# Expert matrices loaded, waited for and released in quarters of 512 KB

## The chip, the cores and the metric

The kernel runs on one core of one Trainium2 chip. The metric is the time of one execution on the device in microseconds, as the median of several runs; a shorter time is better. A profile of one execution stands beside it and is where all rows below come from.

## The reference

One decoder layer over 256 positions of width 1024, in float32. After a mixer (gMLP, differential attention and stick-breaking attention, gated and projected) comes a grouped top-2 mixture of experts, which is what this change touches:

```python
D_MODEL = 1024; SEQ = 256; N_EXPERTS = 16; D_FF_EXPERT = 512
gate = jnp.sum(jax.nn.one_hot(idx, N_EXPERTS, dtype=jnp.float32) * w[..., None], axis=1)
h = jax.nn.silu(jnp.einsum('td,edf->tef', xt, w1)) * jnp.einsum('td,edf->tef', xt, w3)
h = h * gate[:, :, None].astype(h.dtype)
y = jnp.einsum('tef,efd->td', h, w2)
```

There are 16 experts, each with three matrices (w1 and w3 of 1024 x 512, w2 of 512 x 1024), 2 MB each: 96 MB in all, and every byte is read once. They are by far the largest input.

## The kernel before

The code is written engine by engine, with semaphores by hand; each engine runs its own program, and an order of work for the mixer is written out in a table. The mixer fills the first half of the span. The second half is the expert stage.

**The passes.** The expert stage is a sequence of passes; two passes (`y` = 0 and 1) make a round `m`. The first round is written out, the others are a loop, `expert_pass(m, y)`. A pass gathers rows for two experts into 128 slots and computes, on TensorE, four strips of 32 slots, each with the matrices of its own expert (`strips`, L1682). Its stages are: `w1` (8 row blocks k of the matrix, 64 matmul records), a scatter of the pass before (L1693), `w3` (64 records), one half of the next gather (L1673), the transposes of the product (L1754), the other half, and `w2` (64 records, for two halves b of the output columns). ScalarE and VectorE do the silu, the product and the evictions between these stages. In the trace there are four rounds, so eight passes; below they are passes 0 to 7.

**The slots.** SBUF holds nine slots of 2 MB: two pairs for w1 (`W1_SLOTS`, one for each y), one pair for w2 (`W2_SLOTS`), and for w3 a left slot for each y (`W3_LEFT`) and one right slot (`W3_RIGHT`) for both. So the w1 and the left w3 matrices are loaded two passes ahead, and the right w3 and the w2 matrices one pass ahead: their slot is refilled as soon as the pass before has read it.

**The loads.** SyncE (SP) issues every load of a matrix, in a fixed order, on one queue. Each matrix is split in halves along its 16 KB per partition: `load_half` moves 2048 floats, 8 KB in a row, for each of 128 partitions: 1 MB. TensorE tells with a semaphore that it has read the first half of a slot (`w1_half`, `w3_half`, `w2_half`) and the whole (`w1_done`, `w3_done`, `y_done`); SP waits for it, issues, and goes on to the next wait. Each half has a semaphore for its landing (`w1_in`, `w3_left_in`, `w3_right_in`, `w2_in`), for which TensorE waits before the first matmul that reads it. Eighteen half loads are issued before the routing is known, as the slots of the mixer come free: the left w3 of pass 1, w1, w3 and w2 of pass 0, and w1 of pass 1. The loop of SP begins when the plan of the rounds is there (`planned`). It issues the other 78, in the order in which TensorE frees the slots: w1, right w3, w2, left w3.

Other loads of interest: the mixer's `w_in` chunks lie in rows of 512 floats (2 KB), its `w_up` chunks in rows of 1024 floats (4 KB), and the final gain (L500) is read into 128 partitions in rows of 4 KB, 512 KB in all.

Of the kernel before, what the change touches and what calls it, by code (L numbers as in the profile page):

```python
# [32 lines left out]
def trunk(nc, x, norm_mix_gain, w_in, gmlp_w_s, gmlp_b_s, gmlp_v_gain, diff_lambda, diff_subln_gain,  # L33
# [35 lines left out]
    W1_SLOTS, W2_SLOTS, W3_LEFT, W3_RIGHT, LATE_SLOT = ((7, 6), (2, 4)), (5, 1), (0, 8), 3, 8  # L69
# [73 lines left out]
    with ExitStack() as ctx:  # L143
# [3 lines left out]
        def sem(name):  # L147
            return ctx.enter_context(nc.semaphore(name))
# [7 lines left out]
        def at(name, shape, offset, dt=F32R):  # L156
# [105 lines left out]
        slot_full = [sem(f"slot_full{s}") for s in range(RING)]  # L262
        w1_in = [[sem(f"w1_in{n}{b}") for b in range(2)] for n in range(2)]
        w3_left_in = [[sem(f"w3_left_in{n}{b}") for b in range(2)] for n in range(2)]
        w3_right_in, w2_in = [sem(f"w3_right_in{b}") for b in range(2)], [sem(f"w2_in{b}") for b in range(2)]
        ld_x = [sem(f"ld_x{a}") for a in range(TT)]
# [43 lines left out]
            sem(n) for n in ("sel", "gated", "counts_taken", "filled", "xg_a", "xg_d"))  # L310
        w1_half, w1_done, w3_half, w3_done, w2_half = (
            sem(n) for n in ("w1_half", "w1_done", "w3_half", "w3_done", "w2_half"))
        cols_done, cols_ready, selT_ready, silu_ready, he_ready, he_turned, heT_ready = (
# [3 lines left out]
        y_done, ye_a, ye_d = (sem(n) for n in ("y_done", "ye_a", "ye_d"))  # L317
# [81 lines left out]
        def fills(m, y, i):  # L399

            return 4 * m + 2 * y + i + 5
# [18 lines left out]
        def _(sp):  # L420
            for a in range(TT):
                sp.dma_start(h_sb[:, a, :], x[0, a * P:(a + 1) * P, :]).then_inc(ld_x[a], 16)
            sp.dma_start(gain_rows, norm_mix_gain.rearrange("a (k p) -> (a k) p", p=P)).then_inc(ld_gain, 16)
            def load_half(b, slot, matrix, e, landed):

                part = slice(b * 2048, (b + 1) * 2048)
                sp.dma_start(slot_at(slot)[:, part], matrix[0, e].rearrange("(p k) n -> p (k n)", p=P)[:, part])\
                  .then_inc(landed[b], 16)

            def load_pair(b, slots, matrix, idx, landed):  # L430
                for slot, e in zip(slots, idx):
                    load_half(b, slot, matrix, e, landed)

            for i in range(NC):
                if i == NC - 6:

                    sp.wait_ge(a_ready, TT)
                    for b in range(2):
                        load_half(b, W3_LEFT[1], moe_w3, 2, w3_left_in[1])
                if i >= MIX_RING:  # L440
                    sp.wait_ge(*unit_read(last_unit[i - MIX_RING]))
                dst = ring[:, i % MIX_RING, :].rearrange("p (k n) -> p k n", k=chunks[i].shape[1])
                if i == 0:
                    sp.dma_start(dst[:, :, 0:HALF], chunks[i][:, :, 0:HALF]).then_inc(first_half, 16)
                    sp.dma_start(dst[:, :, HALF:CW], chunks[i][:, :, HALF:CW]).then_inc(slot_full[0], 16)
                else:
                    sp.dma_start(dst, chunks[i]).then_inc(slot_full[i % MIX_RING], 16)
# [11 lines left out]
            for j in W1_SLOTS[0]:  # L459
                mixer_left(j)  # L460
            for b in range(2):
                load_pair(b, W1_SLOTS[0], moe_w1, (0, 1), w1_in[0])
            for j, e, landed in ((W3_LEFT[0], 0, w3_left_in[0]), (W3_RIGHT, 1, w3_right_in)):
                mixer_left(j)
                for b in range(2):
                    load_half(b, j, moe_w3, e, landed)
            for slots, matrix, idx, landed in ((W2_SLOTS, moe_w2, (0, 1), w2_in), (W1_SLOTS[1], moe_w1, (2, 3), w1_in[1])):
                for j in slots:
                    mixer_left(j)
                for b in range(2):  # L470
                    load_pair(b, slots, matrix, idx, landed)

            def experts(rows, m):
                return [sp.value_load(plan[0:1, row, bass.ds(m, 1)], min_val=0, max_val=E - 1) for row in rows]

            sp.wait_ge(planned, 1)
            last = sp.value_load(plan[0:1, ROUNDS_ROW, 1:2], min_val=MAIN - 1, max_val=ROUNDS - 2)
            with sp.Fori(0, last) as m:
                this_y, next_x, next_y = experts((YA, YB), m), experts((XA, XB), m + 1), experts((YA, YB), m + 1)


                for y, two_on, next_one in ((0, next_x, this_y), (1, next_y, next_x)):
                    n = 2 * m + y + 1
                    sp.wait_ge(w1_half, n)
                    load_pair(0, W1_SLOTS[y], moe_w1, two_on, w1_in[y])
                    sp.wait_ge(w1_done, n)
                    load_pair(1, W1_SLOTS[y], moe_w1, two_on, w1_in[y])
                    sp.wait_ge(w3_half, n)
                    load_half(0, W3_RIGHT, moe_w3, next_one[1], w3_right_in)
                    sp.wait_ge(w3_done, n)  # L490
                    load_half(1, W3_RIGHT, moe_w3, next_one[1], w3_right_in)
                    sp.wait_ge(w2_half, n)
                    load_pair(0, W2_SLOTS, moe_w2, next_one, w2_in)
                    sp.wait_ge(y_done, 4 * m + 2 * y + 2)
                    load_pair(1, W2_SLOTS, moe_w2, next_one, w2_in)
                    for b in range(2):
                        load_half(b, W3_LEFT[y], moe_w3, two_on[0], w3_left_in[y])
            this_y = experts((YA, YB), last)
            sp.wait_ge(w1_done, 2 * last + 1)
            sp.dma_start(gain, final_gain.partition_broadcast(P)).then_inc(ld_final, 16)  # L500
            sp.wait_ge(w3_half, 2 * last + 1)
            load_half(0, W3_RIGHT, moe_w3, this_y[1], w3_right_in)
            sp.wait_ge(w3_done, 2 * last + 1)
            load_half(1, W3_RIGHT, moe_w3, this_y[1], w3_right_in)
            sp.wait_ge(w2_half, 2 * last + 1)
            load_pair(0, W2_SLOTS, moe_w2, this_y, w2_in)
            sp.wait_ge(y_done, 4 * last + 2)
            load_pair(1, W2_SLOTS, moe_w2, this_y, w2_in)
            for a in range(TT):
# [61 lines left out]
        def _(act):  # L571
# [211 lines left out]
            def expert_pass(m, y, first=False):  # L783
                n = 2 * m + y
# [9 lines left out]
                if y:  # L794
                    act.wait_ge(w3_half, 2 * m + 2)
                    gathered_rows(5, 2, fills(m, 0, 1))
                elif first:
                    act.wait_ge(slot_rows_done, 1)
                    act.activation(slot_rows, bank[:, 4, :], ACT.Copy).then_inc(slot_rows_ready, 1)
# [30 lines left out]
        def _(dve):  # L830
# [51 lines left out]
            for i, (rows, first) in enumerate(((3 * STRIP, ROWS + P), (J, ROWS), (J, ROWS + J),  # L882
                                               (STRIP, ROWS + P + 3 * STRIP))):
                part = slice(i * thirds, (i + 1) * thirds)
# [453 lines left out]
            def expert_pass(m, y, first=False):  # L1338
                n = 2 * m + y
# [5 lines left out]
                if y:  # L1345
                    dve.wait_ge(w3_half, 2 * m + 2)
                    gathered_rows(0, fills(m, 0, 0))
# [46 lines left out]
        def _(pe):  # L1394
# [301 lines left out]
            def expert_pass(m, y, first=False):  # L1696
                n = 2 * m + y
# [8 lines left out]
                for k in range(KD):  # L1706
                    if k % 4 == 0:
                        pe.wait_ge(w1_in[y][k // 4], 32 * m + 32)
                    if first and not y and k % 2 == 0:
                        pe.wait_ge(xg_a, k // 2 + 1)  # L1710
                    ins = strips(z1, xgT, y * P, owners, w1, k, KD)
                    if k == 3:
                        ins.then_inc(w1_half, 1)
                ins.then_inc(w1_done, 1)
# [11 lines left out]
                for k in range(KD):  # L1726
                    if k % 4 == 0:
                        pe.wait_ge(w3_left_in[y][k // 4], 16 * m + 16)
                        pe.wait_ge(w3_right_in[k // 4], 32 * m + 16 * y + 16)
                    ins = strips(z3, xgT, y * P, owners, w3, k, KD)  # L1730
                    if k == 3:
                        ins.then_inc(w3_half, 1)
                ins.then_inc(w3_done, 1)
# [24 lines left out]
                pe.wait_ge(heT_ready, n + 1)  # L1758
                for half in range(2):
                    pe.wait_ge(w2_in[half], 64 * m + 32 * y + 32)  # L1760
                    for b in range(2):
                        rhs = [w[:, :, b * CW:(b + 1) * CW] for w in w2]
                        for k in (2 * half, 2 * half + 1):
                            ins = strips(z1 if b else z3, heT, 0, owners, rhs, k, KF)
                        if half:
                            ins.then_inc(y_done, 1)
                        elif b:
                            ins.then_inc(w2_half, 1)
                if apart:
# [44 lines left out]
```

## Time and profile before

| what | value |
|---|---|
| median of 3 runs | 501.6 us (500.98 to 502.38) |
| the profiled execution, its own time | 502.24 us |
| its span in the profile | 500.5 us |
| mean granted TensorE clock | 0.988 |
| TensorE busy | 480.3 us, 96% of the span |
| data moved by DMA | 144.51 MB, mean 289 GB/s |

The span is the time from the first to the last instruction that the profiler saw; the execution's own time has 1.7 us more around it. The busy time of TensorE counts matmuls whose ends are modelled, so it is not a measure of how well it is used. The expert stage lies between about 272 and 490 us of the span.

### The profile page before, as it was taken

The numbers are of one execution on the slowest core, as the hardware profiler recorded it, in microseconds if no ns is written. First come the engines' busy times: TensorE is split into PE (matmuls) and PEld (weight loads), VectorE is DVE, ScalarE is ACT, GpSimd is POOL, SyncE is SP. The second block draws the span as 40 slices with busy tenths as digits, with TensorE's granted clock in tenths as the row PEclk, the third lists the DMA queues.
The fourth block names the chain that finished last, engine by engine and source line by source line (L and its number), as shares of the span: only waits on it lengthen the run. The fifth ranks groups of instructions, "written<-read, shape, count | busy, mean of one in ns | idle before, by whom it ended". The sixth has DMA issues, their size and how long they took to land.

```text
span 500.5 us, 8001 instructions
## 1 busy us (share of the span) xinstructions
PE 480.3 (96%) x3283; PEld 308.0 (62%) x3283; DVE 241.4 (48%) x402; ACT 177.6 (35%) x263; POOL 13.4 (3%) x28
## 2 busy tenths in 40 slices
PE   8999999999999999999998999999999998989993
PEld 7997998788788888888875333434343432424341
DVE  4947766585667385457468350423142310503043
ACT  4745554776793253544272010110111001200113
POOL 4410000000000000000000000000000000000000
PEclk9999999999999999999998999999999998999997
DMA  8995444440444751929795599999999999999912
GB/s 284 380 336 173 170 169 168 169 155 14 169 168 170 287 218 44 389 74 399 299 423 220 227 382 424 420 420 422 420 420 422 423 420 422 422 422 420 422 80 84
DMA packets 34298, 144.51 MB, mean 289 GB/s; under 512 B 2136, under 2 KB 4208, under 8 KB 21984
## 3 DMA queue, kind: packets, MB, share of 16 engines
q1 hardware_dynamic: 33824, 143.14, 72.5%
q0 software_dynamic: 448, 1.00, 0.7%
q8 instruction: 19, 0.31, 0.3%
q14 instruction: 7, 0.06, 0.0%
HBM read 143.09 MB, written 1.05 MB: 288 GB/s over the span
## 4 chain that ended last, share of the span: by engine, by line
PE 83%; DMA 10%; DVE 3%; ACT 2%; issue 1%; DVEq 0%; SPq 0%
PE bank L1442 31%; PE bank L1682 27%; PE bank L1429 12%; DMA ring<-in_moe_w 10%; PE bank L1693 3%; PE bank L1673 2%; DVE work L1352 1%; PE bank L1540 1%; PE bank L1407 1%; PE bank L1754 1%; DMA h_sb<-in_x 1%; DVE rt L1137 1%; PE bank L1527 1%; PE bank L1554 0%; ACT gate L823 0%
## 5 line engine op out<-in xcount | busy, mean ns | idle before, releaser
L1682 PE MATMUL bank<-ring,work 128*32 128x512 f32 x1360 | 171.4, 595 | 2.4 <-DMA ring<-in_moe_w 1.7
L1682 PEld LDWEIGHTS bank<-ring,work 128*32 128x32 f32 x1360 | 46.7, 110 | 91.2 <-issue 86.7
L847 DVE TENSOR_TENSOR ring_lo<-ring,w_hi 128x2048 fp32r<-128x2048 f32 x38 | 86.3, 2286 | 18.1 <-ACT w_hi L603 17.9
L603 ACT ACTIVATE w_hi<-ring 128x2048 fp32r<-128x2048 f32 x37 | 70.4, 1913 | 55.6 <-DMA ring<-in_w_in 27.8
L1442 PE MATMUL bank<-w_hi,x_hi 128*128 128x512 f32 x144 | 39.4, 396 | 0.0
L1352 DVE SCALAR_TENSOR_TENSOR work<-bank,st,work 128x512 f32<-128x512 f32 x8 | 9.0, 1129 | 62.0 <-PE bank L1682 62.0
L1442 PE MATMUL bank<-w_hi,x_lo 128*128 128x512 f32 x144 | 38.6, 389 | 0.0
L1442 PE MATMUL bank<-ring_lo,x_hi 128*128 128x512 f32 x144 | 38.5, 389 | 0.0
L1682 PE MATMUL bank<-late_slot,work 128*32 128x512 f32 x176 | 30.0, 625 | 1.8 <-DMA ring<-in_moe_w 1.8
L1442 PEld LDWEIGHTS bank<-w_hi,x_lo 128*128 128x128 f32 x144 | 27.0, 188 | 5.7
L1442 PEld LDWEIGHTS bank<-ring_lo,x_hi 128*128 128x128 f32 x144 | 27.0, 188 | 5.7
L1329 DVE TENSOR_TENSOR work<-bank,block_gain 128x512 f32<-128x512 f32 x8 | 5.5, 692 | 51.7 <-PE bank L1682 51.7
L1442 PEld LDWEIGHTS bank<-w_hi,x_hi 128*128 128x128 f32 x144 | 26.4, 188 | 6.2 <-issue 0.8
L1335 DVE TENSOR_TENSOR ye_lo<-bank,ye_hi 128x512 fp32r<-128x512 f32 x16 | 11.1, 692 | 39.6 <-ACT ye_hi L781 39.5
L781 ACT ACTIVATE ye_hi<-bank 128x512 fp32r<-128x512 f32 x16 | 9.6, 598 | 49.4 <-PE bank L1682 49.4
L793 ACT ACTIVATE work<-bank,st 128x512 f32<-128x512 f32 x8 | 5.5, 689 | 54.8 <-PE bank L1682 54.7
L1429 PE MATMUL bank<-x_hi,w_hi 128*128 128x256 f32 x160 | 22.7, 290 | 0.0
L1673 PE MATMUL bank<-sel,h_hi 128*128 128x256 f32 x80 | 22.5, 312 | 0.0
L801 ACT ACTIVATE work<-bank 128x512 f32<-128x512 f32 x8 | 4.8, 599 | 48.8 <-PE bank L1754 48.8
L1429 PEld LDWEIGHTS bank<-x_hi,w_hi 128*128 128x128 f32 x160 | 20.2, 191 | 1.8 <-ACT x_hi L594 0.9
L1682 PEld LDWEIGHTS bank<-late_slot,work 128*32 128x32 f32 x176 | 8.3, 114 | 20.9 <-issue 20.9
L1429 PE MATMUL bank<-x_hi,ring_lo 128*128 128x256 f32 x160 | 20.9, 284 | 0.0
(290 smaller groups left out, 619.9 us busy)
## 6 DMA issues: line engine op xcount, KB each, us to landing
ring<-in_moe_w SPq DMA_DIRECT2D x88, 1024.0 KB, 15.6
ring<-in_w_in SPq DMA_DIRECT2D x13, 2048.0 KB, 9.1
late_slot<-in_moe_w SPq DMA_DIRECT2D x8, 1024.0 KB, 18.4
ring<-in_w_out SPq DMA_DIRECT2D x2, 2048.0 KB, 11.1
ring<-in_w_in SPq DMA_DIRECT2D x2, 1024.0 KB, 8.5
ring<-in_w_up_b SPq DMA_DIRECT2D x1, 2048.0 KB, 8.6
ring<-in_w_up_c SPq DMA_DIRECT2D x1, 2048.0 KB, 7.4
ring<-in_w_up_a SPq DMA_DIRECT2D x1, 2048.0 KB, 7.5
```

What stands on the lines that cost most here:

```text
L603: act.activation(hi(q), raw(q), ACT.Copy).then_inc(w_hi_ready, 1)
L781: act.activation(ye_hi[:, b, :], bank[:, z, :], ACT.Copy).then_inc(ye_a, 1)
L793: act.activation(silu, bank[:, z1, :], ACT.Silu, scale=col(COLS + 2 * y + 1)).then_inc(silu_ready, 1)
L847: dve.tensor_tensor(lo(q), raw(q), hi(q).bitcast(F32), ALU.subtract).then_inc(w_lo_ready, 1)
L1329: dve.tensor_tensor(xgT[:, k:k + 2, :], bank[:, 4, :].rearrange("p (k j) -> p k j", j=ROWS), block_gain[:, k:k + 2].unsqueeze(2).to_broadc ...
L1335: dve.tensor_tensor(ye_lo[:, b, :], bank[:, z, :], ye_hi[:, b, :].bitcast(F32), ALU.subtract).then_inc(ye_d, 1)
L1352: dve.scalar_tensor_tensor(out=he.rearrange("p (f q) -> p q f", f=KF), in0=bank[:, z3, :].rearrange(by_f, f=KF), scalar=col(COLS + 2 * y), ...
L1429: ins = pe.matmul(dst[:, i * T:(i + 1) * T], w[:, k, i * P:(i + 1) * P], xp[:, k, :], start=(part + i + k == 0), stop=(part == 2 and k == ...
L1442: ins = pe.matmul(bank[:, b + a, :], sp[:, k0 + k, rows], w[:, k, :], start=(first and part + k == 0), stop=(last and part == 2 and k == 3))
L1673: ins = pe.matmul(bank[:, b, (k - k0) * ROWS:(k - k0 + 1) * ROWS], part[:, a, k * P:(k + 1) * P], sel[:, a, :], start=(a == 0 and part is ...
L1682: ins = pe.matmul(bank[cols, dst, :], lhsT[:, k, first + j * STRIP:first + (j + 1) * STRIP], rhs[e][:, k, :], start=(k == 0), stop=(k == n ...
L1693: pe.matmul(bank[:, 2 * b + a, :], selT[:, y, a * P:(a + 1) * P], part[:, b, :], start=False, stop=False, skip_group_check=True)
```

## The change

Every matrix of an expert is loaded in four quarters of 1024 floats per partition (4 KB in a row, 512 KB) instead of two halves. Each landing semaphore array has four members instead of two. TensorE waits for each quarter of w1 and w3 before the two row blocks k that lie in it, and for w2 before one row block; the last two quarters of w2 are waited for together. The release is finer too: `w1_part` and `w3_part` are raised after row blocks 1, 3 and 5, and `w2_part` after row blocks 0 and 1; `w1_done`, `w3_done` and `y_done` stay where they were. In the w2 stage the loop over the two column halves b now stands inside the first, the second and the last two quarters, where before it stood inside the two halves. SP's waits and loads follow, written as loops with a new function `after`.

```diff
-            def load_half(b, slot, matrix, e, landed):
+            def load_part(b, slot, matrix, e, landed):
-                part = slice(b * 2048, (b + 1) * 2048)
+                part = slice(b * 1024, (b + 1) * 1024)
...
+            def after(b, part, done, n):
+
+                if done is y_done:
+                    if b == 3:
+                        return
+                    sp.wait_ge(*((done, 2 * n) if b == 2 else (part, 2 * n + (b - 1))))
+                else:
+                    sp.wait_ge(*((done, n) if b == 3 else (part, 3 * n + (b - 2))))
...
-                    sp.wait_ge(w1_half, n)
-                    load_pair(0, W1_SLOTS[y], moe_w1, two_on, w1_in[y])
-                    sp.wait_ge(w1_done, n)
-                    load_pair(1, W1_SLOTS[y], moe_w1, two_on, w1_in[y])
-                    sp.wait_ge(w3_half, n)
-                    load_half(0, W3_RIGHT, moe_w3, next_one[1], w3_right_in)
-                    sp.wait_ge(w3_done, n)
-                    load_half(1, W3_RIGHT, moe_w3, next_one[1], w3_right_in)
-                    sp.wait_ge(w2_half, n)
-                    load_pair(0, W2_SLOTS, moe_w2, next_one, w2_in)
-                    sp.wait_ge(y_done, 4 * m + 2 * y + 2)
-                    load_pair(1, W2_SLOTS, moe_w2, next_one, w2_in)
-                    for b in range(2):
-                        load_half(b, W3_LEFT[y], moe_w3, two_on[0], w3_left_in[y])
+                    for b in range(4):
+                        after(b, w1_part, w1_done, n)
+                        load_pair(b, W1_SLOTS[y], moe_w1, two_on, w1_in[y])
+                    for b in range(4):
+                        after(b, w3_part, w3_done, n)
+                        load_part(b, W3_RIGHT, moe_w3, next_one[1], w3_right_in)
+                    for b in range(4):
+                        after(b, w2_part, y_done, n)
+                        load_pair(b, W2_SLOTS, moe_w2, next_one, w2_in)
+                    for b in range(4):
+                        load_part(b, W3_LEFT[y], moe_w3, two_on[0], w3_left_in[y])
...
-                    if k % 4 == 0:
-                        pe.wait_ge(w3_left_in[y][k // 4], 16 * m + 16)
-                        pe.wait_ge(w3_right_in[k // 4], 32 * m + 16 * y + 16)
+                    if k % 2 == 0:
+                        pe.wait_ge(w3_left_in[y][k // 2], 16 * m + 16)
+                        pe.wait_ge(w3_right_in[k // 2], 32 * m + 16 * y + 16)
                     ins = strips(z3, xgT, y * P, owners, w3, k, KD)
-                    if k == 3:
-                        ins.then_inc(w3_half, 1)
+                    if k in (1, 3, 5):
+                        ins.then_inc(w3_part, 1)
...
-                for half in range(2):
-                    pe.wait_ge(w2_in[half], 64 * m + 32 * y + 32)
+                for part in ((0,), (1,), (2, 3)):
+                    for k in part:
+                        pe.wait_ge(w2_in[k], 64 * m + 32 * y + 32)
```

On SP, this is the second pass of the loop before, from the wait for the right w3 slot to the end of the pass:

```order
L427 DMA ring<-in_moe_w 128x2048 [waits w3_half]
L427 DMA ring<-in_moe_w 128x2048 [waits w3_done]
L427 DMA ring<-in_moe_w 128x2048 [waits w2_half]
L427 DMA ring<-in_moe_w 128x2048
L494 REGISTER_ALU
L427 DMA ring<-in_moe_w 128x2048 [waits y_done]
L427 DMA ring<-in_moe_w 128x2048
L427 DMA late_slot<-in_moe_w 128x2048 x2
```

The same place of the changed kernel:

```order
L427 DMA ring<-in_moe_w 128x1024 [waits w3_part] x3
L427 DMA ring<-in_moe_w 128x1024 [waits w3_done]
L481 ISA
L427 DMA ring<-in_moe_w 128x1024 [waits w2_part]
L427 DMA ring<-in_moe_w 128x1024
L427 DMA ring<-in_moe_w 128x1024 [waits w2_part]
L427 DMA ring<-in_moe_w 128x1024
L427 DMA ring<-in_moe_w 128x1024 [waits y_done]
L427 DMA ring<-in_moe_w 128x1024 x3
L427 DMA late_slot<-in_moe_w 128x1024 x4
```

The matrices come in the same order; each load became two of half the size, and one wait stands ahead of each quarter of w3 and of the first three quarters of w2. A pass has 24 loads where it had 12.

On TensorE, this is the w3 stage of the first pass in the loop before (`w3_left_in00` is the landing of half 0 of the left slot for y = 0):

```order
L1729 REGISTER_ALU [waits w3_left_in00]
L1682 MATMUL bank<-ring,work 32x512 [waits w3_right_in0]
L1682 MATMUL bank<-ring,work 32x512 x15
L1682 MATMUL bank<-ring,work 32x512 [waits w3_right_in1,w3_left_in01]
L1682 MATMUL bank<-ring,work 32x512 x15
```

And in the changed kernel, where the helper stands at L1686:

```order
L1733 REGISTER_ALU [waits w3_left_in00]
L1686 MATMUL bank<-ring,work 32x512 [waits w3_right_in0]
L1686 MATMUL bank<-ring,work 32x512 x7
L1686 MATMUL bank<-ring,work 32x512 [waits w3_right_in1,w3_left_in01]
L1686 MATMUL bank<-ring,work 32x512 x7
L1686 MATMUL bank<-ring,work 32x512 [waits w3_right_in2,w3_left_in02]
L1686 MATMUL bank<-ring,work 32x512 x7
L1686 MATMUL bank<-ring,work 32x512 [waits w3_right_in3,w3_left_in03]
L1686 MATMUL bank<-ring,work 32x512 x7
```

The stage has the same matmuls in the same order, and waits after every 8 of them instead of every 16. The w2 stage of the changed kernel has its waits in three places:

```order
L1686 MATMUL bank<-ring,work 32x512 [waits w2_in0]
L1686 MATMUL bank<-ring,work 32x512 x7
L1686 MATMUL bank<-ring,work 32x512 [waits w2_in1]
L1686 MATMUL bank<-ring,work 32x512 x7
L1686 MATMUL bank<-ring,work 32x512 [waits w2_in3,w2_in2]
L1686 MATMUL bank<-ring,work 32x512 x15
```

Before, it waited for a half ahead of its first and of its 17th matmul; the wait ahead of the 17th is still there, and now takes the landing of the last two quarters.

## Rows read from the trace of the kernel before

**Rows 1.** The page: DMA share in tenths and GB/s, in 40 slices.

```profile
DMA  8995444440444751929795599999999999999912
GB/s 284 380 336 173 170 169 168 169 155 14 169 168 170 287 218 44 389 74 399 299 423 220 227 382 424 420 420 422 420 420 422 423 420 422 422 422 420 422 80 84
```

**Rows 2.** The page: the chain that ended last, by engine.

```profile
PE 83%; DMA 10%; DVE 3%; ACT 2%; issue 1%; DVEq 0%; SPq 0%
```

**Rows 3.** Waits of TensorE, 262 to 500 us: total, times, longest.

```profile
PE bank L1682 <- DMA ring<-in_moe_w: 3.5, 2, 1.8
```

**Rows 4.** The chain in order of time, 385 to 460 us: start, us, what.

```profile
388.60 3.61 PE bank L1682 x32
...
392.37 24.11 DMA ring<-in_moe_w
...
416.62 5.37 PE bank L1682 x32
...
422.01 24.30 DMA ring<-in_moe_w
...
446.35 7.12 PE bank L1682 x64
```

**Rows 5.** Timeline of TensorE, passes 5 to 7: start, us, group, idle before it.

```profile
416.62 0.87 PE L1682 MATMUL bank<-late_slot,work 128*32 128x512 f32 x3 [1.76 <-DMA ring<-in_moe_w]
...
446.35 7.07 PE L1682 MATMUL bank<-ring,work 128*32 128x512 f32 x64 [1.73 <-DMA ring<-in_moe_w]
...
456.33 7.07 PE L1682 MATMUL bank<-ring,work 128*32 128x512 f32 x64
...
482.55 7.07 PE L1682 MATMUL bank<-ring,work 128*32 128x512 f32 x64
```

**Rows 6.** Windows of the load stream; last columns: granted clock, DMA share, GB/s.

```profile
294.00:298.00 4.00, 4.00 (x40) 1.17 (x36) 0.37 (x1) 0.60 (x1) 0.00 (x0) 1.00 0.85 289
...
300.00:400.00 100.00, 99.18 (x839) 37.94 (x841) 27.06 (x45) 12.10 (x22) 0.00 (x0) 1.00 1.01 422
```

**Rows 7.** DMA issues, windows 279.2:422.1 and, last row, 279.2:279.5.

```profile
ring<-in_moe_w SPq DMA_DIRECT2D x61, 1024.0 KB, 16.7
late_slot<-in_moe_w SPq DMA_DIRECT2D x4, 1024.0 KB, 18.4
...
ring<-in_moe_w SPq DMA_DIRECT2D x1, 1024.0 KB, 5.1
```

**Rows 8.** Waits of SP, whole span: total, times, longest.

```profile
SPq L477 <- DVE plan L1254: 18.9, 1, 18.9
SPq L427 <- PE bank L1682: 119.5, 35, 6.2
```

**Rows 9.** Timeline of SP: the loads of w_up_a and of the final gain.

```profile
175.14 0.37 SPq L447 DMA_DIRECT2D ring<-in_w_up_a  x1
...
443.56 0.34 SPq L500 DMA_DIRECT2D ring<-in_final_gain  x1
```

**Rows 10.** Windows in the mixer, same columns: rows of 4 KB, then of 2 KB.

```profile
178.00:180.00 2.00, 2.00 (x11) 1.65 (x10) 1.26 (x2) 1.65 (x2) 0.00 (x0) 1.00 1.03 412
...
14.00:22.00 8.00, 7.98 (x63) 7.60 (x63) 7.94 (x24) 6.33 (x5) 3.96 (x7) 1.00 1.05 387
```

**Rows 11.** Single DMA issues at 436.8, 443.6, 450.2 and 464.0 us: last, us to landing.

```profile
late_slot<-in_moe_w SPq DMA_DIRECT2D x1, 1024.0 KB, 26.9
...
ring<-in_final_gain SPq DMA_DIRECT2D x1, 512.0 KB, 21.4
...
ring<-in_moe_w SPq DMA_DIRECT2D x1, 1024.0 KB, 17.3
...
ring<-in_moe_w SPq DMA_DIRECT2D x1, 1024.0 KB, 15.8
```

**Rows 12.** SP's instructions of the expert loads, 225 to 500 us: min/median/max ns.

```profile
L427 SPq DMA_DIRECT2D ring<-in_moe_w x86: 328/333/3377, 225.0 to 464.0; - x86
```

**Rows 13.** Windows around the two waits: granted clock is the third last column.

```profile
418.00:422.00 4.00, 4.00 (x32) 1.45 (x28) 0.00 (x0) 0.00 (x0) 0.00 (x0) 0.71 1.01 422
```

More of the change, by code:

```diff
@@ L262, in trunk @@
         slot_full = [sem(f"slot_full{s}") for s in range(RING)]
-        w1_in = [[sem(f"w1_in{n}{b}") for b in range(2)] for n in range(2)]
-        w3_left_in = [[sem(f"w3_left_in{n}{b}") for b in range(2)] for n in range(2)]
-        w3_right_in, w2_in = [sem(f"w3_right_in{b}") for b in range(2)], [sem(f"w2_in{b}") for b in range(2)]
+        w1_in = [[sem(f"w1_in{n}{b}") for b in range(4)] for n in range(2)]
+        w3_left_in = [[sem(f"w3_left_in{n}{b}") for b in range(4)] for n in range(2)]
+        w3_right_in, w2_in = [sem(f"w3_right_in{b}") for b in range(4)], [sem(f"w2_in{b}") for b in range(4)]
         ld_x = [sem(f"ld_x{a}") for a in range(TT)]
@@ L310, in trunk @@
             sem(n) for n in ("sel", "gated", "counts_taken", "filled", "xg_a", "xg_d"))
-        w1_half, w1_done, w3_half, w3_done, w2_half = (
-            sem(n) for n in ("w1_half", "w1_done", "w3_half", "w3_done", "w2_half"))
+        w1_part, w1_done, w3_part, w3_done, w2_part = (
+            sem(n) for n in ("w1_part", "w1_done", "w3_part", "w3_done", "w2_part"))
         cols_done, cols_ready, selT_ready, silu_ready, he_ready, he_turned, heT_ready = (
@@ L431, in load_pair @@
                 for slot, e in zip(slots, idx):
-                    load_half(b, slot, matrix, e, landed)
+                    load_part(b, slot, matrix, e, landed)
             for i in range(NC):
@@ L437, in _ @@
                     sp.wait_ge(a_ready, TT)
-                    for b in range(2):
-                        load_half(b, W3_LEFT[1], moe_w3, 2, w3_left_in[1])
+                    for b in range(4):
+                        load_part(b, W3_LEFT[1], moe_w3, 2, w3_left_in[1])
                 if i >= MIX_RING:
@@ L460, in _ @@
                 mixer_left(j)
-            for b in range(2):
+            for b in range(4):
                 load_pair(b, W1_SLOTS[0], moe_w1, (0, 1), w1_in[0])
@@ L464, in _ @@
                 mixer_left(j)
-                for b in range(2):
-                    load_half(b, j, moe_w3, e, landed)
+                for b in range(4):
+                    load_part(b, j, moe_w3, e, landed)
             for slots, matrix, idx, landed in ((W2_SLOTS, moe_w2, (0, 1), w2_in), (W1_SLOTS[1], moe_w1, (2, 3), w1_in[1])):
@@ L469, in _ @@
                     mixer_left(j)
-                for b in range(2):
+                for b in range(4):
                     load_pair(b, slots, matrix, idx, landed)
@@ L483, in _ @@
                     n = 2 * m + y + 1
-                    sp.wait_ge(w1_half, n)
-                    load_pair(0, W1_SLOTS[y], moe_w1, two_on, w1_in[y])
-                    sp.wait_ge(w1_done, n)
-                    load_pair(1, W1_SLOTS[y], moe_w1, two_on, w1_in[y])
-                    sp.wait_ge(w3_half, n)
-                    load_half(0, W3_RIGHT, moe_w3, next_one[1], w3_right_in)
-                    sp.wait_ge(w3_done, n)
-                    load_half(1, W3_RIGHT, moe_w3, next_one[1], w3_right_in)
-                    sp.wait_ge(w2_half, n)
-                    load_pair(0, W2_SLOTS, moe_w2, next_one, w2_in)
-                    sp.wait_ge(y_done, 4 * m + 2 * y + 2)
-                    load_pair(1, W2_SLOTS, moe_w2, next_one, w2_in)
-                    for b in range(2):
-                        load_half(b, W3_LEFT[y], moe_w3, two_on[0], w3_left_in[y])
+                    for b in range(4):
+                        after(b, w1_part, w1_done, n)
+                        load_pair(b, W1_SLOTS[y], moe_w1, two_on, w1_in[y])
+                    for b in range(4):
+                        after(b, w3_part, w3_done, n)
+                        load_part(b, W3_RIGHT, moe_w3, next_one[1], w3_right_in)
+                    for b in range(4):
+                        after(b, w2_part, y_done, n)
+                        load_pair(b, W2_SLOTS, moe_w2, next_one, w2_in)
+                    for b in range(4):
+                        load_part(b, W3_LEFT[y], moe_w3, two_on[0], w3_left_in[y])
             this_y = experts((YA, YB), last)
@@ L500, in _ @@
             sp.dma_start(gain, final_gain.partition_broadcast(P)).then_inc(ld_final, 16)
[L501 to L508, printed above, removed]
+            for b in range(4):
+                after(b, w3_part, w3_done, 2 * last + 1)
+                load_part(b, W3_RIGHT, moe_w3, this_y[1], w3_right_in)
+            for b in range(4):
+                after(b, w2_part, y_done, 2 * last + 1)
+                load_pair(b, W2_SLOTS, moe_w2, this_y, w2_in)
             for a in range(TT):
@@ L794, in expert_pass @@
                 if y:
-                    act.wait_ge(w3_half, 2 * m + 2)
+                    act.wait_ge(w3_part, 6 * m + 5)
                     gathered_rows(5, 2, fills(m, 0, 1))
@@ L1345, in expert_pass @@
                 if y:
-                    dve.wait_ge(w3_half, 2 * m + 2)
+                    dve.wait_ge(w3_part, 6 * m + 5)
                     gathered_rows(0, fills(m, 0, 0))
@@ L1706, in expert_pass @@
                 for k in range(KD):
-                    if k % 4 == 0:
-                        pe.wait_ge(w1_in[y][k // 4], 32 * m + 32)
+                    if k % 2 == 0:
+                        pe.wait_ge(w1_in[y][k // 2], 32 * m + 32)
                     if first and not y and k % 2 == 0:
@@ L1711, in expert_pass @@
                     ins = strips(z1, xgT, y * P, owners, w1, k, KD)
-                    if k == 3:
-                        ins.then_inc(w1_half, 1)
+                    if k in (1, 3, 5):
+                        ins.then_inc(w1_part, 1)
                 ins.then_inc(w1_done, 1)
@@ L1726, in expert_pass @@
                 for k in range(KD):
-                    if k % 4 == 0:
-                        pe.wait_ge(w3_left_in[y][k // 4], 16 * m + 16)
-                        pe.wait_ge(w3_right_in[k // 4], 32 * m + 16 * y + 16)
+                    if k % 2 == 0:
+                        pe.wait_ge(w3_left_in[y][k // 2], 16 * m + 16)
+                        pe.wait_ge(w3_right_in[k // 2], 32 * m + 16 * y + 16)
                     ins = strips(z3, xgT, y * P, owners, w3, k, KD)
-                    if k == 3:
-                        ins.then_inc(w3_half, 1)
+                    if k in (1, 3, 5):
+                        ins.then_inc(w3_part, 1)
                 ins.then_inc(w3_done, 1)
@@ L1758, in expert_pass @@
                 pe.wait_ge(heT_ready, n + 1)
-                for half in range(2):
-                    pe.wait_ge(w2_in[half], 64 * m + 32 * y + 32)
+                for part in ((0,), (1,), (2, 3)):
+                    for k in part:
+                        pe.wait_ge(w2_in[k], 64 * m + 32 * y + 32)
                     for b in range(2):
                         rhs = [w[:, :, b * CW:(b + 1) * CW] for w in w2]
-                        for k in (2 * half, 2 * half + 1):
+                        for k in part:
                             ins = strips(z1 if b else z3, heT, 0, owners, rhs, k, KF)
-                        if half:
+                        if part == (2, 3):
                             ins.then_inc(y_done, 1)
                         elif b:
-                            ins.then_inc(w2_half, 1)
+                            ins.then_inc(w2_part, 1)
                 if apart:
```

## The prediction

> **What bounds the kernel now.** I read the page first. TensorE is busy nearly everywhere, so the question is where it waits or runs slow; and from the 25th slice on, the DMA engines are also full, at 420 to 424 GB/s, until they fall to 80 some 25 us before the end [rows 1]. The chain agrees: 83% TensorE, and 10% DMA [rows 2]. The waits say how much that is in idle time: two waits for an expert matrix, 3.5 us together [rows 3]. The chain in order of time shows where: a right w3 half of pass 5, issued at 392.37 and landed 24.1 us later, then the same half of pass 6, issued at 422.01 and landed at 446.31 [rows 4]. The timeline has the two waits of 1.76 and 1.73 us, at 416.6 and 446.35 [rows 5]. From 446.35 on TensorE waits for no load. So the end stands a fixed distance behind the landing of that half of pass 6: what moves this landing moves the end, and no more.
>
> A transfer that lands 24 us after its issue has 24 us of others ahead of it. There the moment of release counts for nothing. What counts is when the stream of loads began, whether it ever ran dry, and its pace. It begins when the plan is there: SP waits 18.9 us for it [rows 8], issues the first load at 279.3, and by the one issued at 422.01 it has issued 61 + 4 = 65 of 1 MB [rows 7]. The pace is 422 GB/s, so 1048.6 KB / 422 = 2.485 us for each MB. It runs dry once: in 294 to 298 it moved 289 GB/s of 422, which is 4 x (1 - 289/422) = 1.26 us lost [rows 6]. That is pass 0: SP had issued the right w3 and waited for the first half of w2 to be read.
>
> **The change part by part.**
>
> *Finer release.* In passes 1 to 6 there is a backlog, so it gives 0. In pass 0 the first w2 release comes after a quarter of the stage instead of half, which at 7.07 us for the stage [rows 5] is 1.8 us earlier, more than the 1.26 us of the hole; the quarters of w3 before it are each released earlier as well. So the hole closes: **-1.3 us** on every landing behind it. Bounds: 0 (it stays) and -1.3.
>
> *Finer wait.* In pass 6 TensorE needs the first 512 KB of the right w3 where it needed 1 MB: half of 2.485, **-1.2 us**. The next quarters land some 1.3 us apart and are read in 7.07 / 4 = 1.8 us each, so no wait follows inside the stage. In pass 5 the same, but pass 6 waits again behind it, so it isn't counted.
>
> *Smaller transfers, shorter rows.* This is the term that decides. The stream now has rows of 4 KB instead of 8 KB. The trace has three kinds of rows at full DMA share: 8 KB at 422 GB/s [rows 6]; the w_in chunks with 2 KB at 387; and inside w_up_a, issued at 175.1 [rows 9], with 4 KB at 412 [rows 10]. A second look at 4 KB rows is the final gain, which went through the full stream: the 1 MB ahead of it landed at 436.8 + 26.9 = 463.7, the gain at 443.6 + 21.4 = 465.0, and the next 1 MB at 450.2 + 17.3 = 467.5 [rows 11]. So 512 KB in 4 KB rows took about 1.3 us and the MB behind it 2.5. It is also a transfer of just the size of a quarter, with its own completion. I take 412 GB/s: 2.545 us for each MB, 0.060 more. Over the 64.5 MB up to that quarter: **+3.9 us**. Bounds: 422 (no difference), 0; 387 (2 KB rows, 2.71 us), +14.5. The nearest rows are the two of 4 KB, so I stay with them.
>
> The Trainium skill, "DMA: Bandwidth & Descriptors", section "Rules for kernel authors", asks for 1 MiB or more per DMA for full bandwidth, which speaks against this change. The same page, section "SWDGE vs HWDGE vs iDMA", gives 408.7 GB/s for a stream issued from SP in rows of 4 KiB; by that figure (an estimate) a MB takes 2.566 us and this term is +5.2 instead of +3.9. The trace's 412 lies close to it.
>
> *More instructions.* SP issues 24 loads in a pass instead of 12, at 0.33 us each [rows 12], with moves perhaps 0.5: 12 us in a pass of some 26, and always ahead of the DMA, which takes 1.27 us for each. Cover gone, SP would hold the stream; it is 2.5 times faster. Some issues take up to 3.4 us [rows 12], late in the stage, where SP is held back by the queue; a queue that is full isn't dry, so 0. TensorE has more waits, but they are for transfers that landed long ago everywhere except in passes 5 and 6: 0. The reordered w2 has the same matmuls: 0. ScalarE and VectorE wait for the same moment (`w3_part` at the second quarter): 0.
>
> *What is late next.* Between the first quarter of the right w3 and the last of w2 in pass 6 lie 5.5 MB: 5.5 x 2.545 = 14.0 us. TensorE wants the last two quarters of w2 half a stage after its w2 begins: (456.33 - 446.35) + 3.5 = 13.5 us [rows 5]. A wait of **+0.5 us**. Before, the five half loads took 12.4 us and there was none. Pass 7 has cover: the last load was issued at 464.0 and landed at 479.8 [rows 11]. It will land 78 x 0.060 - 1.3 = 3.4 us later, at 483.2, and is wanted half a stage into the w2 of pass 7: 482.55 + 3.5 = 486.1 [rows 5], or 487.9 with the delay.
>
> *Sum.* -1.3 - 1.2 + 3.9 + 0.5 = +1.9 us. The profiled execution took 502.24 us, so its like takes 504.1. The runs of before have a median of 501.6, 0.6 lower than the profiled one; against that: **503.5 us**. A measurement here tells about 0.3%, 1.5 us, from no change (500.1 to 503.1).
>
> **The rivals.**
>
> *A. The pace stays at 422, and the change is faster.* For it: 512 KB in the gain took 1.3 us, read from rows rounded to 0.1, and 1.24 would be no difference. Against it: the 412 and 387 of the mixer, which fall with the length of a row. Then the sum is -1.3 - 1.2 = -2.5, and the end of pass 5's first wait too: 499.1. It decides at 2.5 / 64.5 = 0.039 us per MB, that is, at a pace of 415 GB/s: above, it is faster; below, slower.
>
> *B. The clock falls as well.* The wait of 1.76 us in pass 5 was followed by a granted clock of 0.71 in 418 to 422 [rows 13], and 32 records took 5.37 us instead of 3.61 [rows 4]: 1.7 us. The wait of 1.73 in pass 6 wasn't (7.12 for 64). Now both are longer: pass 6's first quarter lands 1.4 us later, and pass 5, if its clock falls again, comes 0.6 later. So TensorE waits about 2.5 us, and a fall after it is likelier. It would cost 1.7 and take away the 0.5 of w2: +1.2, to 504.7. But runs of before may have had it too, which the one trace doesn't tell, and then the difference stays.
>
> *C. Each transfer costs something of its own.* A lone MB lands 5.1 us after its issue [rows 7], 2.6 more than its data take. In the stream none of it shows. If 0.05 to 0.1 us of it did for each of 64.5 transfers more, that is +3 to +6: 506 to 509. Against it is the gain's 1.3 us. The Trainium skill, "DMA: Bandwidth & Descriptors", section "Anatomy of one DMA", gives a fixed 2.0 us for each DMA; in series it would be over 100 us, and by that rule the trace disagrees, since loads of 1 MB land 2.5 us apart.
>
> *D. It comes to nothing.* The pace lies at 414 to 416 and the terms cancel, 501.6.
>
> **How the numbers follow.** My forecast has 0.45 (pace 409 to 414, no clock difference: +1 to +3, 502.6 to 504.6); B 0.18; C 0.09; A 0.10; D 0.18. The forecast's lower third lies inside 503.1. Faster: A, 0.09. Same: D, a third of the forecast and a bit of A: 0.33. Slower: 0.58. The range leaves out A's lower half and C's upper part: 500.3 to 506.3; the forecast's own is 502.2 to 505.
>
> **What would show it.** The page of the changed kernel: slices of 410 to 413 GB/s where 420 to 424 stood (pace); no window below that between 281 and 470 (hole closed). Waits of TensorE on the right w3 in passes 5 and 6 of 2 us or more, and one of about half a us inside w2 of pass 6. Pass 6's w3 starting at about 447.7. The forecast is wrong if the pace is 416 or more, or if a wait shows at a place that I gave cover: then the order of the loads, or SP, matters after all.

## The result, and the profile after

The changed kernel takes 504.97 us in the median of 12 runs (504.13 to 506.70). The kernel before, run beside it, takes 502.37 us (12 runs, 500.88 to 505.13). The ratio is 1.0059, with a 95% interval of 1.0042 to 1.0076: slower by 0.6%, or 2.1 to 3.8 us. The forecast was 503.5 us, +1.9. The medians lie 2.6 us apart; 0.8 of the 1.5 us between 503.5 and 504.97 is the kernel before, which took 501.6 in the three runs known then and 502.37 here.

The profiled execution took 504.68 us, its span is 502.9. The page of the changed kernel, DMA share and GB/s in 40 slices:

```profile
DMA  8994444440444933919893799999999999999932
GB/s 283 380 334 173 165 168 167 168 168 1 167 167 169 352 151 121 376 67 404 314 409 148 283 413 408 411 407 408 408 409 409 409 411 409 410 409 410 410 133 84
```

Where 420 to 424 GB/s stood [rows 1], there are 407 to 411, and the DMA engines are no less busy. Windows of the same load stream as [rows 6], then one around each wait of passes 5 and 6 (the last three columns are granted clock, DMA share and GB/s):

```profile
282.00:294.00 12.00, 11.31 (x96) 3.67 (x88) 4.25 (x10) 1.19 (x2) 0.00 (x0) 1.00 1.01 385
294.00:298.00 4.00, 4.00 (x38) 1.54 (x31) 1.57 (x4) 1.20 (x2) 0.00 (x0) 1.00 1.03 410
300.00:400.00 100.00, 99.18 (x842) 37.15 (x844) 27.14 (x44) 12.08 (x22) 0.00 (x0) 1.00 1.03 409
416.00:420.00 4.00, 2.62 (x27) 1.01 (x31) 0.00 (x0) 0.00 (x0) 0.00 (x0) 1.00 1.03 410
446.00:450.00 4.00, 1.99 (x20) 0.70 (x24) 0.00 (x0) 0.00 (x0) 0.00 (x0) 1.00 1.03 410
```

The hole at 294 to 298 is closed (410 where 289 stood), the steady pace is 409, and there is something new: 385 in the first 12 us. The waits of TensorE in 262 to 503 us, which were 3.5 us in two times [rows 3]:

```profile
PE bank L1686 <- DMA ring<-in_moe_w: 8.4, 4, 3.7
```

The timeline of TensorE has their places, answering [rows 5] (start, us, group, idle before it):

```profile
417.38 0.63 PE L1686 MATMUL bank<-late_slot,work 128*32 128x512 f32 x3 [3.72 <-DMA ring<-in_moe_w]
...
431.47 3.64 PE L1686 MATMUL bank<-ring,work 128*32 128x512 f32 x32 [0.48 <-DMA ring<-in_moe_w]
...
448.01 7.07 PE L1686 MATMUL bank<-ring,work 128*32 128x512 f32 x64 [3.63 <-DMA ring<-in_moe_w]
...
462.18 3.64 PE L1686 MATMUL bank<-ring,work 128*32 128x512 f32 x32 [0.56 <-DMA ring<-in_moe_w]
```

The first and third are those of before, twice as long. The second and fourth are new: the last two quarters of w2 in passes 5 and 6.

Two traces of this kernel must not be laid over each other by their zero. The stream starts when the plan is there, which here was 1.3 us earlier. The timeline of SP, first load behind the plan (before: 279.3), and the same 32 matmuls of TensorE in the first 13 us, of the changed kernel:

```profile
278.02 0.89 SPq L427 DMA_DIRECT2D ring<-in_moe_w  x2
...
6.88 3.84 PE L1411 MATMUL bank<-xn,h_sb 128*128 128x128 f32 x32 [0.61 <-DVE xn L865]
```

In the kernel before these 32 matmuls, at the same start of 6.88, had taken 5.64 us:

```profile
6.88 5.64 PE L1407 MATMUL bank<-xn,h_sb 128*128 128x128 f32 x32 [0.33 <-DVE xn L861]
```

The change does not touch them; the difference is one of the two executions. Counted from the first load behind the plan, the w3 stage of pass 6 begins at 448.01 - 278.02 = 170.0 us, where it began at 446.35 - 279.3 = 167.05: **2.9 us later**, where the forecast had 1.4. To this comes the new wait in w2, 0.56. The w2 stage of pass 7 begins 485.00 - 278.02 = 206.98 us behind the first load, before 482.55 - 279.3 = 203.25 [rows 5]: the expert stage is some 3.7 us longer. The profiled span is only 2.4 longer, since its start was 1.3 shorter; the medians, 2.6 apart, are the better measure of the whole.

### The profile page after: what moved, and what is told of

It is laid out like the page before. It is cut to its first block, busy times and chain, and to the rows that moved or that the text cites. A ratio compares the mean times of both kernels' runs of the same rounds, so it can differ in the third digit from the quotient of the medians.

```text
span 502.9 us, 8255 instructions
## 1 busy us (share of the span) xinstructions
PE 476.9 (95%) x3283; PEld 305.9 (61%) x3283; DVE 241.4 (48%) x402; ACT 177.4 (35%) x263; POOL 12.2 (2%) x28
## 4 chain that ended last, share of the span: by engine, by line
PE 70%; SPq 17%; DMA 5%; DVE 4%; issue 2%; ACT 1%; DVEq 0%
PE bank L1446 31%; PE bank L1686 17%; SPq L427 16%; PE bank L1433 11%; DMA ring<-in_moe_w 3%; PE bank L1677 2%; PE bank L1697 2%; DMA ring<-in_w_in 1%; PE bank L1544 1%; DVE work L1356 1%; DVE x_lo L876 1%; SPq L474 1%; DVE rt L1141 1%; PE bank L1531 1%; PE bank L1758 0%
## 5 line engine op out<-in xcount | busy, mean ns | idle before, releaser
L1686 PE MATMUL bank<-ring,work 128*32 128x512 f32 x1360 | 170.3, 594 | 5.4 <-DMA ring<-in_moe_w 4.7
L1686 PEld LDWEIGHTS bank<-ring,work 128*32 128x32 f32 x1360 | 46.7, 110 | 94.4 <-issue 88.4
L1686 PE MATMUL bank<-late_slot,work 128*32 128x512 f32 x176 | 28.3, 593 | 3.7 <-DMA ring<-in_moe_w 3.7
L1686 PEld LDWEIGHTS bank<-late_slot,work 128*32 128x32 f32 x176 | 7.8, 110 | 21.6 <-issue 21.6
## 6 DMA issues: line engine op xcount, KB each, us to landing
late_slot<-in_moe_w SPq DMA_DIRECT2D x16, 512.0 KB, 15.4
```

Of the source, the lines that this page charges most:

```text
L1686: ins = pe.matmul(bank[cols, dst, :], lhsT[:, k, first + j * STRIP:first + (j + 1) * STRIP], rhs[e][:, k, :], start=(k == 0), stop=(k == n ...
```

## The experiments

Two questions: is it the length of the rows or the number of transfers that makes the stream slower; and does the end hang on nothing but the landing of the right w3 of pass 6?

**E1, 512 KB transfers with rows of 8 KB.**

```diff
-                sp.dma_start(slot_at(slot)[:, part], matrix[0, e].rearrange("(p k) n -> p (k n)", p=P)[:, part])\
-                  .then_inc(landed[b], 16)
+                for odd in range(2):
+                    sp.dma_start(slot_at(slot)[odd::2, part],
+                                 matrix[0, e].rearrange("(p k) n -> p (k n)", p=P)[odd::2, part])\
+                      .then_inc(landed[b], 16)
```

> The kernel before, with each 1 MB half moved as two transfers of 512 KB (even and odd partitions), so rows stay 8 KB and the number of transfers is that of the changed kernel. TensorE's waits and releases are those of before. If the row length sets the pace (my theory), the stream in 300 to 400 us runs at 420 to 424 GB/s, the right w3 half of pass 6 lands 167 to 168 us after the first load behind the plan (before: 167.0), and the time is within 0.3% of before. If each transfer costs something of its own (rival C), the stream falls to 409 to 412 GB/s here too, and the time is 3 to 5 us above before.

Measured: 503.36 us (12 runs) against 502.49, ratio 1.0007 (0.9988 to 1.0027): no difference that can be told. Windows of E1, then its w3 stage of pass 6:

```profile
282.00:294.00 12.00, 11.31 (x96) 3.75 (x92) 4.25 (x10) 1.20 (x2) 0.00 (x0) 1.00 0.99 389
298.00:302.00 4.00, 4.00 (x33) 2.45 (x35) 0.69 (x1) 0.06 (x1) 0.00 (x0) 1.00 0.96 348
300.00:400.00 100.00, 98.80 (x838) 37.03 (x840) 27.14 (x44) 12.12 (x22) 0.00 (x0) 1.00 1.01 421
...
447.36 7.07 PE L1684 MATMUL bank<-ring,work 128*32 128x512 f32 x64 [1.72 <-DMA ring<-in_moe_w]
```

With the same number of transfers as the changed kernel, the backlogged stream runs at 421 GB/s: there the number costs nothing. But the first 12 us ran at 389 instead of 425, and 298 to 302, some 20 us into the stream, at 348. The w3 stage of pass 6 began 447.36 - 278.26 = 169.1 us behind the first load, 1 us more than the upper end of what was expected. So rival C has a part of the truth, in the start. E1 doesn't show that it is the size alone: its transfers also reach only 64 of the 128 partitions each, which no run took apart.

**E2, 1 MB transfers with rows of 4 KB.**

```diff
-                part = slice(b * 2048, (b + 1) * 2048)
+                def quarters(ap):
+                    return ap.rearrange("p (h q n) -> p h q n", h=2, q=2)[:, :, b, :]
...
-                for k in range(KD):
+                for i, k in enumerate((0, 1, 4, 5, 2, 3, 6, 7)):
```

> The kernel before, with halves of 1 MB that hold quarters 0 and 2, or 1 and 3, of each partition's 16 KB: rows of 4 KB, 96 transfers as before. Row blocks are computed in the order 0, 1, 4, 5, 2, 3, 6, 7 (w2: 0, 2, 1, 3), and ScalarE's gather waits for w3_done instead of w3_half. Theory: pace 408 to 411 GB/s, the right w3 half of pass 6 lands 65 x 0.08 = 5 us later than before behind the plan, a wait of about 1 us more inside w2 of passes 5 and 6, so 4.5 to 6.5 us above before: slower than the changed kernel, since neither the finer wait nor the closed hole is there. Rival C: pace 420 to 424 and no slower than before.

Measured: 507.54 us (6 runs), ratio 1.0081 (1.0051 to 1.0111), 4.1 us above before by the ratio and 5.0 by the medians. Windows of E2, then its w3 stage of pass 6:

```profile
282.00:294.00 12.00, 11.31 (x96) 3.71 (x92) 4.25 (x10) 1.78 (x3) 0.00 (x0) 1.00 1.01 405
294.00:298.00 4.00, 4.00 (x40) 1.17 (x36) 0.37 (x1) 0.60 (x1) 0.00 (x0) 1.00 0.86 342
300.00:400.00 100.00, 98.92 (x835) 37.81 (x837) 26.76 (x45) 12.11 (x22) 0.00 (x0) 1.00 1.03 409
...
450.26 8.77 PE L1683 MATMUL bank<-ring,work 128*32 128x512 f32 x64 [2.60 <-DMA ring<-in_moe_w]
```

The steady pace is 409 GB/s, as in the changed kernel to the unit, with half its transfers. The pace is a matter of the row. The first 12 us are near it here, 405: so the 385 of the changed kernel belongs to its small transfers. The w3 stage of pass 6 began 450.26 - 279.22 = 171.0 us behind the first load, 4.0 later than before. The waits of about 1 us inside w2 that were expected did not come: TensorE's waits for loads were 4.51 and 2.60, both at w3, and 0.25. That E2 is slower than the changed kernel can't be told from the times, whose intervals overlap.

**E3, the hole closed with halves.** SP's first round is written out (`m` a number, not a register), and its first pass issues the left w3 ahead of w2.

```diff
-            with sp.Fori(0, last) as m:
+            def load_round(m, order):
...
+            USUAL, LEFT_FIRST, NEEDED_FIRST = ("w1", "w3r", "w2", "w3l"), ("w1", "w3r", "w3l", "w2"), ("w3r", "w2", "w1", "w3l")
+            load_round(0, (LEFT_FIRST, USUAL))
+            with sp.Fori(1, last) as m:
+                load_round(m, (USUAL, USUAL))
```

> The kernel before, halves kept; SP's first round is written out, and in pass 0 the left w3 (free at w3_done) is issued ahead of w2, so the stream has work in 294 to 298 us. Theory: no window of the stream below 410 GB/s from 282 on, every later landing 1.0 to 1.3 us earlier, and the end 1.0 to 1.3 us earlier: 0.2% faster, at the edge of what can be told. Rival (the hole is no loss, as the wait that binds is elsewhere): landings move and the end doesn't.

Measured: 500.81 us (12 runs), ratio 0.9970 (0.9946 to 0.9993): faster by 0.1 to 0.5%. The hole at 294 to 298 is gone. No window below 410 GB/s had been expected, but 322 to 326 ran at 352, which loses some 0.7 us. Only one wait is left, in the w3 stage of pass 6, at 443.17 - 277.11 = 166.1 us behind the first load, 1.0 less than before:

```profile
294.00:298.00 4.00, 4.00 (x38) 1.21 (x31) 1.21 (x3) 0.75 (x2) 0.00 (x0) 1.00 1.00 418
...
322.00:326.00 4.00, 4.00 (x41) 1.08 (x30) 0.69 (x1) 0.63 (x2) 0.00 (x0) 1.00 0.97 352
...
443.17 8.77 PE L1692 MATMUL bank<-ring,work 128*32 128x512 f32 x64 [2.96 <-DMA ring<-in_moe_w]
```

Counted from the first load, the hole was worth about a microsecond, and it could be had without a smaller transfer. The edit does a second thing, though. With its first round written out, SP issues the first load 4.5 us behind the plan (the last cast of the plan at 272.6), where it took 5.6 before (273.7 to 279.3). So a part of the 1.5 us that E3 gains by the ratio may be this earlier start; no run has the one without the other.

**E4, quarters, waited for two at a time.**

```diff
-                    if k % 2 == 0:
-                        pe.wait_ge(w3_left_in[y][k // 2], 16 * m + 16)
-                        pe.wait_ge(w3_right_in[k // 2], 32 * m + 16 * y + 16)
+                    if k % 4 == 0:
+                        for part in (k // 2, k // 2 + 1):
+                            pe.wait_ge(w3_left_in[y][part], 16 * m + 16)
+                            pe.wait_ge(w3_right_in[part], 32 * m + 16 * y + 16)
```

> The changed kernel, quarters loaded and released as there, but TensorE waits for two quarters of w1 and w3 together ahead of row blocks 0 and 4. Theory: only the finer wait is gone, which was worth one quarter, 1.28 us, in pass 6: the end 1.3 us later than that of the changed kernel, 3.7 to 4.5 us above before. Rival (the finer waits cost TensorE something or gain nothing): within 0.3 us of the changed kernel or faster than it.

Measured: 507.10 us (6 runs), ratio 1.0079 (1.0051 to 1.0108); the changed kernel has 1.0059, so the two intervals overlap and the times alone don't tell them apart. The traces do in the place:

```profile
449.71 7.07 PE L1686 MATMUL bank<-ring,work 128*32 128x512 f32 x64 [1.48 <-DMA ring<-in_moe_w]
```

The w3 stage of pass 6 begins 449.71 - 278.26 = 171.45 us behind the first load, 1.5 later than in the changed kernel. Some 0.35 us of that is a slower start of the stream (351 GB/s against 369, 4 to 12 us behind the first load). The wait inside w2 isn't there, which gives 0.6 of it back. The finer wait was worth about what one quarter takes, 1.28 us, at that place.

**E5, what is needed first goes first, with halves.** The bytes and transfers are those of before. Passes 0 to 3 keep the order; in passes 4 and 5 SP issues right w3, w2, w1, left w3.

```diff
-            with sp.Fori(0, last) as m:
+            def load_round(m, order):
...
+            USUAL, LEFT_FIRST, NEEDED_FIRST = ("w1", "w3r", "w2", "w3l"), ("w1", "w3r", "w3l", "w2"), ("w3r", "w2", "w1", "w3l")
+            load_round(0, (USUAL, USUAL))
+            load_round(1, (USUAL, USUAL))
+            with sp.Fori(2, last) as m:
+                load_round(m, (NEEDED_FIRST, NEEDED_FIRST))
```

> The kernel before, halves kept; rounds 0 and 1 of SP written out in the old order, and in the last round of the loop (passes 4 and 5) the order w3 right, w2, w1, w3 left instead of w1, w3 right, w2, w3 left: the loads that the next pass needs go ahead of those that the pass after it needs. The bytes and the pace stay. Theory (the end hangs on the landing of the right w3 of pass 6 alone): that half lands about 10 us earlier, TensorE waits for no load in passes 5 and 6, and nothing takes the wait's place, as w1 of pass 7 was 20 us early: the 3.5 us of waits and 1.7 us of lower clock go, 4 to 5.5 us or 0.8 to 1.1% below before. Rival (the stream as a whole bounds the end, whatever its order): the waits move to pass 7 and the time stays within 1.5 us of before.

Measured: 496.24 us (6 runs), ratio 0.9870 (0.9848 to 0.9892): 1.3% faster than before. TensorE waits for no expert matrix any more; all that is left in 262 to 505 us:

```profile
PE bank L1672 <- DVE rt L1191: 3.6, 1, 3.6
PE bank L1765 <- DVE work L1363: 1.5, 7, 0.2
PE bank L1693 <- ACT work L812: 0.7, 1, 0.7
```

The stream has the pace of before, 422 GB/s, and is no shorter (it ends some 201 us behind the first load in both), with TensorE at full clock over its last part. Its first load also went out 1.1 us earlier behind the plan, as in E3, but the hole of pass 0 became deeper by as much (180 GB/s in 294 to 298, where 289 stood), so that this gave nothing:

```profile
294.00:298.00 4.00, 4.00 (x40) 1.04 (x32) 0.81 (x2) 0.60 (x1) 0.00 (x0) 1.00 0.55 180
...
400.00:470.00 70.00, 69.58 (x593) 25.09 (x588) 15.65 (x25) 8.53 (x15) 0.00 (x0) 1.00 1.01 422
```

So with halves the end hung on the place in the queue of the right w3 that the next pass needs, and the whole amount at this pace did not bound it.

**E6, the same order with quarters.** The changed kernel with E5's order in passes 4 and 5, in its own loops over four parts.

> The changed kernel, quarters as there, with the order of loads of the run beside it (needed first in passes 4 and 5). Theory: the slower pace of 4 KB rows (409 GB/s) puts the last loads about 5 us later than with halves, and pass 7 has only some 2 us to spare, so a wait of 2 to 3 us appears in pass 7: 2 to 4 us above the kernel with halves in the same order, and still below before. Rival (quarters cost something on TensorE or SP, not only in the stream): more than 5 us above it, with lower busy shares in stages that wait for no load.

Measured: 501.13 us (12 runs), ratio 0.9971 (0.9951 to 0.9991), 4.9 us above E5; 2 to 4 had been expected. The one wait for a load is in pass 7:

```profile
471.36 0.63 PE L1693 MATMUL bank<-late_slot,work 128*32 128x512 f32 x3 [3.58 <-DMA ring<-in_moe_w]
...
472.00:476.00 4.00, 4.00 (x24) 1.24 (x20) 0.00 (x0) 0.00 (x0) 0.00 (x0) 0.57 1.03 410
...
282.00:294.00 12.00, 11.31 (x93) 3.77 (x96) 4.03 (x9) 2.06 (x4) 0.00 (x0) 1.00 0.96 356
```

It lasts 3.6 us, and the granted clock fell to 0.57 behind it, which costs 1.7 (below): 5.3 us, of which 4.9 show in the medians. I had put the wait at 2 to 3; the first 12 us ran at 356 GB/s, slower than in any other run. Stages that wait for no load took 7.07 us as before: quarters cost nothing on TensorE.

**E7, E5 with the hole closed.**

> As the run with halves needed first, and in pass 0 the left w3 is issued ahead of w2, which closes the hole. Theory: no load is waited for in either, so the hole's 1.3 us no longer reach the end: within 0.5 us of that run. If that run still has a wait in pass 7, this one is earlier by up to 1.3 us.

Measured: 496.97 us (6 runs), ratio 0.9883 (0.9860 to 0.9906), which overlaps E5's; the medians are 0.7 us apart, and in the traces the w2 stage of pass 7 begins 204.6 us behind the first w1 stage in both. What closing the hole was worth in E3 is worth nothing where no load is waited for.

## Why the prediction was right, and what in it was not

**The direction, and its cause.** Slower, because rows of 4 KB lower the pace of a stream that TensorE waits for. E1 and E2 show it from both sides: 421 GB/s with 8 KB rows in 512 KB transfers, 409 with 4 KB rows in 1 MB.

**The pace term was too small.** I took 412 GB/s from a window of 2 us in the mixer, and the final gain beside it was not a second load of the same kind: `final_gain.partition_broadcast(P)` reads one row of 4 KB 128 times; 100 us of the new stream ran at 409. That is 64.5 x (1048.6 / 409 - 1048.6 / 422) = 5.1 us, not 3.9: 1.2 of the 1.5 us by which the stage of pass 6 came later than forecast. The figure that the prediction had from the Trainium skill, "DMA: Bandwidth & Descriptors", section "SWDGE vs HWDGE vs iDMA", for a stream in rows of 4 KiB, 408.7, agrees with the new trace. Its advice of 1 MiB per DMA, section "Rules for kernel authors", agrees in the start of the stream and not behind it: 512 KB transfers reach 421 GB/s there (E1).

**The hole closed, and part of it was taken back.** 410 GB/s stand in 294 to 298, as expected, and E3, with a small dip of its own, has the stage of pass 6 1.0 us nearer to the first load. But in the changed kernel the first 12 us ran at 385 instead of 409: 12 x (1 - 385 / 409) = 0.7 us. I had given C, a cost of each transfer, 0.09, with its price on all 64.5 of them; it shows, and only in the start. (The fixed 2.0 us that the prediction took for C from the Trainium skill, "DMA: Bandwidth & Descriptors", section "Anatomy of one DMA", are given there for DMAs issued from GpSimd; these loads are issued from SP.)

**The finer wait** was -1.2 in the sum; E4 shows 1.5 at the place, some 0.35 of it from its slower start.

**The wait in w2** was expected in pass 6 with 0.5 us and measured with 0.56. There was one in pass 5 too, 0.48, that I had not named; the longer wait behind it, for the w3 of pass 6, takes it in.

**The sum.** With the sizes measured, the stage of pass 6 should start 1.4 + 1.2 + 0.7 = 3.3 us later; it started 2.9 later. The remaining 0.4 is not assigned. That it began at 448.01 where "about 447.7" was forecast is luck in part: this execution's stream had started 1.3 us earlier, and counted from there the stage was 1.5 us later than forecast.

**SP and TensorE.** The twice as many issues cost nothing, though the page looks otherwise: of the chain that ended last, 17% is SP's. The chain in order of time, 440 to 470 us, shows how:

```profile
445.50 1.02 SPq L427
...
446.62 15.43 DMA ring<-in_moe_w
...
462.18 3.64 PE bank L1686 x32
```

An issue here takes 1.0 us, where the median before was 0.33 [rows 12]: SP is held until earlier loads have landed. This load lands 15.4 us after its issue; the one of before took 24.3 [rows 4]. So less is under way at a time. It isn't a fixed number of transfers: the longest time from issue to landing in 300 to 475 us, times the pace, gives as estimates 12 transfers (6.5 MB) in the changed kernel, 11 (11.6 MB) before, 18 (9.7 MB) in E1 and 7 (7.7 MB) in E2. What sets it was not settled. The stream never ran empty (409 to 410 GB/s throughout), so this moved nothing. A chain that goes through a held issue is a chain through the DMA stream.

**Rival A** (pace unchanged, faster) fell with the 409. **Rival B**, a fall of the clock behind these waits, did not happen in this trace, though the waits were twice as long: 1.00 in both windows above. It isn't ruled out for the others: the profiled execution had a mean granted clock of 0.991, the other eleven 0.978 to 0.986, and no trace shows where they lost it. **D** (no difference) fell with the interval.

## What to carry to other kernels

Where an engine waits for loads in a long queue, first find the one landing that the end hangs on, and look at what stands ahead of it in the queue that isn't needed yet. Reordering the loads of two passes gave 1.3%; cutting the loads finer lost 0.6%, because the shorter row was paid for on every byte of the stream and the finer wait was earned once. If smaller pieces are wanted, keep the row long, and count the start of the stream, where small transfers were slower. In reading two traces, count from the event that starts the stage, not from the span's start.

## What the runs showed of the hardware that I had not expected

**The small transfers were slow only while the stream started.** In 282 to 294 us, the first 12 us or so behind the plan: 425 GB/s in E3 and before with 1 MB in 8 KB rows, 405 in E2 with 1 MB in 4 KB rows, but 385, 368 and 356 in the changed kernel, E4 and E6 with 512 KB in 4 KB rows, and 389 in E1 with 512 KB in 8 KB rows. The streams don't start at the same moment; 4 to 12 us behind each one's first load the figures are 423 before and in E3, 398 in E2, 369, 351 and 340 in the changed kernel, E4 and E6, and 374 in E1. In the backlog, 300 to 400 us, the size made no difference; E1 was slow once more in between, with 348 in 298 to 302. The DMA share in 282 to 294 was 0.96 to 1.01 in all, so the engines were hardly idle. Why packets take longer there was not settled, and no run varied the rate of issue.

**The clock after a wait.** Of the twelve waits for loads that were longer than 1.4 us, seven were followed by a fall to the lower of the two levels (1.2 of 2.4 GHz): those of 1.76 us before, 3.60 in E1, 4.51 and 2.60 in E2, 2.96 in E3, 4.42 in E4, 3.58 in E6. Five were not: 1.73 before, 3.72 and 3.63 in the changed kernel, 1.72 in E1, 1.48 in E4. Six of the falls cost 1.7 us each (a stage of 8.77 instead of 7.07 us), that of E4 2.9 us (12.91 from its w3 stage to the next w2, where 9.97 is usual). So the length of the wait alone does not tell whether the clock falls, and a single trace may have it or not. That E5 gained 6.2 us in the medians, and not the 5.2 of waits and lower clock that one trace had, may come from this; it wasn't shown.
